# Differential attention: the norm's scale spread by transposes, the gate multiplied on GpSimd

## The diff under test

The tile `diag` and its semaphore are gone. TensorE waits for the last step of the inverse root and transposes the statistic, repeated over 128 columns, once for each of the four query tiles, where it multiplied a matrix of ones by the diagonal matrices before. The multiplication by the gate goes from VectorE to GpSimd, where it stands behind `far` of the same turn. VectorE's next inverse root waits for `spread` in place of `diag_ready`.

```diff
-        diag = m.sb("diag", [P, G, P])
...
         @block.gpsimd
+            def gate(g):
+                pool.wait_ge(y_ready, g + 1)
+                pool.wait_ge(z_in[g % 2], 16 * (g // 2 + 1))
+                pool.tensor_tensor(y[:, :], y[:, :], z[:, g % 2], ALU.mult).then_inc(gated, 1)
+
...
             for t in range(LAST + 2):
                 n = Turn(t)
-                g = closing(t)
-                if g is not None:
-                    pool.wait_ge(norm_steps, (g + 1) * NORM_STEPS)
-                    pool.wait_ge(spread, g)
-                    pool.tensor_tensor(diag[:, :, :], ident[:, :].unsqueeze(1).broadcast_to([P, G, P]),
-                                       stat[:, 2].unsqueeze(2).broadcast_to([P, G, P]), ALU.mult).then_inc(diag_ready, 1)
                 if 1 <= t <= TURNS:
                     far(Turn(t - 1))
+                if closing(t - 1) is not None:
+                    gate(closing(t - 1))
                 if closing(t - 2) is not None:
                     low_output(closing(t - 2))
...
         @block.tensor
             def spread_scale(g):
-                pe.wait_ge(diag_ready, g + 1)
-                pe.matmul(n_ps[:, :], ones[:, :], diag[:, :, :].rearrange("p g c -> p (g c)"), start=True, stop=True).then_inc(spread, 1)
+                pe.wait_ge(norm_steps, (g + 1) * NORM_STEPS)
+                for j in range(G):
+                    done = pe.transpose(n_ps[:, j * P:(j + 1) * P], stat[:, 2, j:j + 1].broadcast_to([P, P]), ident[:, :])
+                done.then_inc(spread, 1)
...
         @block.vector
             def normalise(g):
                 step = Chain(dve, norm_steps, g * NORM_STEPS)
                 if g:
-                    dve.wait_ge(diag_ready, g)
+                    dve.wait_ge(spread, g)
...
                 dve.scalar_tensor_tensor(y[:, :], outT[:, :], gain[:, 0:1], n_ps[:, :], ALU.mult, ALU.mult).then_inc(y_ready, 1)
-                dve.wait_ge(y_ready, g + 1)
-                dve.wait_ge(z_in[g % 2], 16 * (g // 2 + 1))
-                dve.tensor_tensor(y[:, :], y[:, :], z[:, g % 2], ALU.mult).then_inc(gated, 1)
```

More of the change, by code:

```diff
@@ L1500, in phase_diff @@
         norm_steps = m.sem("norm_steps")
-        diag_ready = m.sem("diag_ready")
         spread = m.sem("spread")
```

## The computation

```python
s = jnp.einsum('ibhqd,ibhkd->ibhqk', qblk, kh) + bias      # two score maps, ALiBi
p = jax.nn.softmax(s, axis=-1)
a = p[0] - lam * p[1]
o = jnp.einsum('bhqk,bhkv->bhqv', a, vh)
...
o = rmsnorm(o, g_norm) * (1.0 - lambda_init)               # over the 128 values of a head
o_b = o * jax.nn.silu(z_b)
```

## Baseline

| what | before |
|---|---|
| time, median of 3 (us) | 3362.8 (3362.44 to 3363.37) |
| profiled execution, its time and span (us) | 3362.45 and 3360.7 |
| PE busy | 3252.0 us, 97% |
| DVE busy | 2022.1 us, 60% |
| ACT busy | 1331.1 us, 40% |
| POOL busy | 1096.5 us, 33% |
| mean granted TensorE clock | 0.990 |

### Profiler output for the unedited kernel

How to read it: one execution, slowest core, us unless ns; L and a number is a source line. 1 busy time by engine, 2 the same in 40 slices (tenths; PEclk the granted TensorE clock), 3 DMA queues, 4 the chain that set the end, 5 groups by cost and what they waited for, 6 DMA issues and landing times. The chain is left out here.

```text
span 3360.7 us, 50920 instructions
## 1 busy us (share of the span) xinstructions
PE 3252.0 (97%) x19012; PEld 2541.1 (76%) x19012; DVE 2022.1 (60%) x4622; ACT 1331.1 (40%) x2171; POOL 1096.5 (33%) x511
## 2 busy tenths in 40 slices
PE   8999999999999999999989988999999888999998
PEld 6888888887888888888867765666666566888887
DVE  3322312226667766676668779888888467556654
ACT  3111111114433443344423336766766565324322
POOL 3322313244333333333333325555555342000000
PEclk9999999999999999999999989999999999999999
DMA  7545545566454544544459964122121366667562
GB/s 224 184 169 179 170 151 171 176 208 199 142 183 143 188 149 155 174 140 146 132 168 300 349 205 118 47 76 73 51 63 38 114 231 234 233 224 243 171 219 73
DMA packets 319013, 555.62 MB, mean 165 GB/s; under 512 B 35694, under 2 KB 115438, under 8 KB 318768
## 3 DMA queue, kind: packets, MB, share of 16 engines
q1 hardware_dynamic: 267296, 471.66, 43.4%
q10 hardware_dynamic: 51472, 80.71, 6.7%
HBM read 382.43 MB, written 169.82 MB: 164 GB/s over the span
## 5 line engine op out<-in xcount | busy, mean ns | idle before, releaser
L778 POOL TENSOR_TENSOR glaf_w_lo<-early_raw,glaf_w_hi 128x1024 fp32r<-128x1024 f32 x140 | 342.9, 2450 | 615.9 <-ACT glaf_w_hi L752 614.3
L807 PE MATMUL glaf_dense_acc<-h_hi,glaf_w_hi 128*128 128x512 f32 x1120 | 450.1, 402 | 0.5 <-ACT glaf_w_hi L752 0.5
L807 PE MATMUL glaf_dense_acc<-h_lo,glaf_w_hi 128*128 128x512 f32 x1120 | 438.5, 392 | 0.0
L807 PE MATMUL glaf_dense_acc<-h_hi,glaf_w_lo 128*128 128x512 f32 x1120 | 435.6, 390 | 0.0
L1800 DVE CUSTOM_DVE_ANT_0 front_p<-diff_s_ps,ahead_table 128x512 f32<-128x512 f32 x544 | 347.1, 686 | 72.6 <-PE diff_s_ps L1662 71.8
L557 POOL TENSOR_TENSOR proj_w_lo<-early_raw,proj_w_hi 128x1024 fp32r<-128x1024 f32 x84 | 202.8, 2414 | 477.4 <-DVE proj_w_hi L507 477.4
L1743 ACT ACTIVATE front_p<-front_p,diff_neg_max 128x2048 f32<-128x2048 f32 (+1 forms) x160 | 278.8, 1743 | 7.6 <-DVE diff_neg_max L1808 7.6
L1686 PE MATMUL diff_oT_ps<-diff_aT,diff_v 128*128 128x512 f32 x544 | 272.5, 602 | 4.9 <-ACT diff_aT L1737 4.9
L215 PE MATMUL proj_acc<-h_hi,proj_w_hi 128*128 128x512 f32 x672 | 263.0, 391 | 0.6 <-POOL proj_w_lo L557 0.6
L1661 PE MATMUL diff_s_ps<-ahead_k,ahead_q_high 128*128 128x512 f32 x544 | 243.9, 448 | 18.6 <-PEq L75 8.7
L217 PE MATMUL proj_acc<-h_hi,proj_w_lo 128*128 128x512 f32 x672 | 261.7, 389 | 0.0
(11 more groups left out here) (223 smaller groups left out, 7144.8 us busy)
## 6 DMA issues: line engine op xcount, KB each, us to landing
early_raw<-in_w_zg SPq DMA_DIRECT2D x180, 512.0 KB, 4.5
early_raw<-in_w_stream SPq DMA_DIRECT2D x80, 512.0 KB, 3.6
scratch_zg<-glaf_dense_out SPq DMA_DIRECT2D x140, 256.0 KB, 2.2
items_raw<-in_w_br SPq DMA_DIRECT2D x120, 256.0 KB, 2.9
merge_gate<-scratch_zg SPq DMA_DIRECT2D x120, 256.0 KB, 3.2
scratch_featT<-proj_out ACTq DMA_DIRECT2D x80, 256.0 KB, 2.4
items_br_hi<-scratch_item_hi SPq DMA_DIRECT2D x60, 256.0 KB, 6.1
items_br_lo<-scratch_item_lo SPq DMA_DIRECT2D x60, 256.0 KB, 6.6
```

What stands on the lines that cost most here:

```text
L778: pool.tensor_tensor(self.w_lo[:, s], self.raw[:, u % self.RAW], self.w_hi[:, s], ALU.subtract).then_inc(self.lo_split, 1)
L807: done = pe.matmul(self.acc[:, u % self.banks], a, x, start=i == 0, stop=i == self.PER - 1)
```

## On the chip

The edit cost 3.5% of the run time.

The changed kernel takes 3479.7 us (median of 4 runs, 3479.5 to 3480.7), the kernel before in the same rounds 3363.1 us: ratio 1.0346, interval 1.0333 to 1.0359, so 116.6 us slower.

| what | before | after |
|---|---|---|
| span of the profiled execution (us) | 3360.7 | 3478.9 |
| PE busy | 3252.0 (97%) | 3290.7 (95%) |
| DVE busy | 2022.1 (60%) | 2002.8 (58%) |
| ACT busy | 1331.1 (40%) | 1331.3 (38%) |
| POOL busy | 1096.5 (33%) | 1103.4 (32%) |

A forecast was written before the change was run, and what follows sets the result against it. TensorE was taken as the bound in the 2048-token heads. Long groups 15 x (5.7 + 1.5 - 0.5) = 100 us, short groups +4, end -1: sum +103, forecast slightly under it at 3460 us, range 3425 to 3485.

The forecast's parts named there:

- TensorE is the bound in the 2048-token heads: In 16 of the 20 groups, TensorE's work was taken to follow without gaps, so that it sets the time.
- The transposes save 0.5 us per group: On TensorE, four transposes replace a spreading product of at most 1.02 us, counted as 0.5 us saved per group.
- Work taken from VectorE is worth almost nothing: Multiply (VectorE) and diagonal (GpSimd) leave engines with idle time in the 2048-token heads, a gain of almost nothing.
- A stall of 5 us per long group: ScalarE waits in order for GpSimd's gate behind `far`, so TensorE's product starts near 2336, not 2330.94: 5 us.
- 0.7 us more for the exponentials queued behind it: ScalarE's two exponentials, queued behind the late gate, hold later units a little more, taking the stall to 5.7 us.
- 1.5 us for the clock: An idle of that kind lowers TensorE's granted clock, seen at 0.50 behind such a gap: 1.5 us added per group.
- The long groups together: Where long turns follow with `far` in front of the gate, 15 times: 15 x (5.7 + 1.5 - 0.5) = 100 us.
- The short groups and the end: Short groups lose some 1.5 us each, 4 together; at the end the missing diagonal gains 1 us.
- A deduction of 6 us: Forecast set slightly under the sum of +103 us, as some of the clock's price hides behind ScalarE.
- That ScalarE might have enough ready to hide the gate: Other outcome: enough work ready for TensorE that the late gate is not felt, giving 3353 us; faster 0.03.

## Review

### Why the forecast held: a late gate in front of an in-order engine, and what was mis-sized

The forecast was 3460 us in a range of 3425 to 3485; the kernel took 3479.7 us, 116.6 us more than before.

The main cause: GpSimd multiplies by the gate only behind its two instructions for the far half of the maps, which wait for a ratio that VectorE computes at the end of its turn. ScalarE has the output's high part in its list ahead of the next turn's evacuations, so in each of the 15 long groups (the outputs 4 to 18 of 20, beside turns of the 2048-token head) it stood 8.38 us before the gate, which in the group read ended at 2347.8, while transposes lay ready. TensorE, which had been without gaps, then idled 4.8 us in each of these groups and ran behind it at a granted clock of 0.50. With the gate put ahead of those two instructions the kernel took 3356.7 us; with the gate left late and only ScalarE's high output moved one turn later, 3353.0 us. Either takes the whole loss away, so it needs both the late gate and the engine that waits for it in order. The page "Perfetto Trace Analysis" of the Trainium skill, section "Tensor Engine Instruction (MATMUL, LD_WEIGHTS)", calls the queues of ScalarE, VectorE and GpSimd strict FIFO (first in, first out); the trace agrees, with an evacuation that started 0.54 us behind the start of `out_hi` though its transposes had been there since 2341.9.

Point by point:

- TensorE is the bound in the 2048-token heads, so a gap there is lost in full. Right: the period of a group grew from 37.56 to 44.37 us, and the time with it.
- The transposes save 0.5 us per group. Right: the spreading took 0.43 us in place of 0.86, and the transposes alone made the kernel 7.9 us faster (3356.2 us).
- Work taken from VectorE is worth almost nothing. Right: with the gate in good time on GpSimd (3356.7 us) the kernel is no faster than with the gate on VectorE (3356.2 us).
- A stall of 5 us per long group, 0.7 us more for the exponentials queued behind it, and 1.5 us for the clock. Together 7.2 us were forecast; measured were 4.95 us for the gap and 2.3 us behind it. The split of those 2.3 us is less sharp than the forecast had it, because the slow clock and the queued exponentials run side by side. With the gate between GpSimd's two instructions TensorE's gap was 2.5 us longer than in the kernel before, and groups that kept the full clock still lost 0.6 us beyond it; groups in which the clock fell lost 1.1 us more. Both terms are real, and their sum was right.
- The long groups together: 15 x 6.7 = 100 us forecast. From the 3rd to the 18th output, 662.25 us after (2084.96 to 2747.21) against 560.46 before (2066.25 to 2626.71): 101.8 us. Right.
- The short groups and the end: +4 and -1 us forecast. This step failed, and it makes some 13 of the 20 us by which the forecast lay low. ScalarE's waits before the first three outputs, after and then before:

```profile
2032.24 0.63 ACT L1759 ACTIVATE diff_out_hi<-diff_y 128x512 fp32r<-128x512 f32 x1 [5.08 <-POOL diff_y L1630]
2051.41 0.63 ACT L1759 ACTIVATE diff_out_hi<-diff_y 128x512 fp32r<-128x512 f32 x1 [4.68 <-POOL diff_y L1630]
2084.96 0.63 ACT L1759 ACTIVATE diff_out_hi<-diff_y 128x512 fp32r<-128x512 f32 x1 [9.89 <-POOL diff_y L1630]
```

```profile
2027.90 0.63 ACT L1758 ACTIVATE diff_out_hi<-diff_y 128x512 fp32r<-128x512 f32 x1 [2.48 <-DVE diff_y L1845]
2042.40 0.63 ACT L1758 ACTIVATE diff_out_hi<-diff_y 128x512 fp32r<-128x512 f32 x1 [2.29 <-DVE diff_y L1845]
2066.25 0.63 ACT L1758 ACTIVATE diff_out_hi<-diff_y 128x512 fp32r<-128x512 f32 x1 [1.73 <-DVE diff_y L1845]
```

From the first to the third output the kernel now takes 52.72 us against 38.35, 14.4 us more (4.7 us up to the second, 9.7 us from there to the third), where 1.5 us a group had been set. The third is the worst of all 20: the group that is output is a short one, but the turns beside it are already those of the 2048-token head, with GpSimd's two instructions at their full length (2.21 and 2.35 us). TensorE idles 6.65 us there:

```profile
2086.13 2.08 PE L1685 MATMUL diff_oT_ps<-diff_aT,diff_v 128*128 128x512 f32 x2 [6.65 <-ACT diff_aT L1738]
```

That the gap is longer than the 4.8 us of the long groups because the short old group leaves TensorE too little to do is argued, not tested. The forecast had counted 15 closings beside long turns and there are 16, the 3rd to the 18th output; the third had been left to the short ones. It had left the clock out for the short ones too; behind the first gap, of 4.27 us, TensorE's value product took 2.08 us in place of 1.12. The first output itself came 4.3 us later (2032.24 against 2027.90), 1.2 us of which was there before the first group's sum of squares (2021.4 against 2020.2). The last outputs gave back 3 us, from the third-last on (50.42 us against 53.54), not 1. Short groups and end together cost some 16 us where 3 had been set.
- A deduction of 6 us, from the sum of +103 us to a forecast of +97, since some of the clock's price would hide behind ScalarE. This failed as well: some of it hides (0.35 us a group with the gate between GpSimd's two instructions), but what was left had already been priced in the 7.2 us, and the long groups cost the 100 us in full.
- That ScalarE might have enough ready to hide the gate did not come true: TensorE had used up what was evacuated 4.8 us before ScalarE came back to evacuating, as the high output stands ahead of the next turn's evacuations in ScalarE's list.

### What to carry to other kernels

When an operation moves to an idle engine, what counts is what stands before it in that engine's list and which engine waits for the result in order: here GpSimd was busy for a third of the time, and ScalarE still stood 8.4 us for the gate. Read from the trace when the new owner would reach it, and place it ahead of work whose inputs come later; or move the reader back in its own list, which here did as well (ratios to the kernel before 0.9965 and 0.9978, with intervals that overlap). In a staggered pipeline, price each stage change by the turns that run at that moment, not by the item that is being finished.

### What the runs showed of the hardware

The clock's answer to a gap of one length is not one answer. Behind the gaps of 4.8 us it fell in each of the 15 long groups of the changed kernel (value pairs of 2.07 or 2.08 us). With the gate between GpSimd's two instructions the gaps were all 2.32 or 2.33 us, and behind them it fell in 10 of 15 groups (granted clock 0.66 in one such window of 3.5 us) and stayed in 5, every third one (1.00 in the window beside a pair of 1.12 us); the fall cost 1.1 us a group. What tells the groups apart is not shown. The page "TensorE: Matmul & The Clock Gate" of the Trainium skill, section "What's actually happening", knows two levels, 1.2 and 2.4 GHz, and the rows agree: 2.08 us for a pair of value products that takes 1.12 us at full clock, and windows with a value between the two (0.66, 0.77, 0.93) are read as mixtures of both.

The slow stretch behind a gap can also swallow a saving: with the gate alone moved and the dearer spreading kept, 0.43 us more work per group, the kernel took 3479.9 us in one run, the same as with both changes. Its slow stretches behind the same gap were 0.14 to 0.52 us shorter in all 15 long groups, and the period of a group was 44.13 us against 44.15. Why a little more work makes the slow stretch shorter is not shown.
